# Weights of the modulation read by row blocks, and the edges of two projections reordered

## The edit

Modulation: a ring tile is now one block of 128 rows by 2048 columns (half of what the stage needs), and the four 512-column quarters go to four groups of 32 PSUM partitions; the sums over row blocks stay in two PSUM banks until the end, where each is copied and transposed. One fill of token transposes follows each tile from the tenth on. First projection: the first two token sums are made by ScalarE, and VectorE takes the token low parts ahead of the context's. Expert tail: the loads of the second projection's first tiles are asked for when GpSimd has asked for the last row; the last pair's GELU is taken in two; two VectorE products move ahead of the last dots; the first of those weight tiles is split into its high and low part in this stage, into memory that the down rows held. Buffers move accordingly.

```diff
@@ phase_modulation
-            ring.load_turn(sp, turn_of(e.io["w_ada"][0], slice(0, CG)), 0)
-            for c in range(1, ADA1):
-                ring.load_turn(sp, turn_of(e.io["w_ada"][0], slice(c * CG, (c + 1) * CG)), c)
+            for i in range(TILES):
+                k, half = divmod(i, HALVES)
+                ring.load(sp, i % SLOTS, e.io["w_ada"][0][k * P:(k + 1) * P, half * D:(half + 1) * D].rearrange("p (j n) -> p j n", n=CG), i // SLOTS)
...
+            for half in range(HALVES):
+                dve.wait_ge(ring.used, TILES - HALVES + half + 1)
+                dve.tensor_copy(cond_rows[:, half], ps[:, half]).then_inc(rows_out, 1)
...
-            for c in range(ADA1):
-                if c >= 2:
-                    pe.wait_ge(rows_out, c - 1)
-                for s in range(SLOTS):
-                    ring.arrived(pe, s, c)
-                    for kk in range(TILE_K):
-                        k = s * TILE_K + kk
-                        at = slice(kk * TILE_M, (kk + 1) * TILE_M)
-                        mm = pe.matmul(ps[at, c % 2], cond_wide[:, k], ring.tile[:, s, kk], start=(s == 0), stop=(s == SLOTS - 1),
-                                       tile_position=(0, kk * TILE_M))
-                    mm.then_inc(ring.used, 1)
-                if c == 0:
-                    pe.wait_ge(part_ready, 1)
-                else:
-                    turn_rows(c - 1)
-                for k in fills_after(c):
+            for i in range(TILES):
+                k, half = divmod(i, HALVES)
+                ring.arrived(pe, i % SLOTS, i // SLOTS)
+                for j in range(QUARTERS):
+                    at = slice(j * TILE_M, (j + 1) * TILE_M)
+                    mm = pe.matmul(ps[at, half], cond_wide[:, k], ring.tile[:, i % SLOTS, j], start=(k == 0), stop=(k == KB - 1),
+                                   tile_position=(0, j * TILE_M))
+                mm.then_inc(ring.used, 1)
+                f = i - X_FROM
+                if 0 <= f < KB:
...
-            turn_rows(ADA1 - 1)
+            for half in range(HALVES):
+                pe.wait_ge(rows_out, half + 1)
+                for i in range(CG // P):
+                    tr = pe.transpose(ps[:, 6 + half, i * P:(i + 1) * P], cond_rows[:, half, i * P:(i + 1) * P], e.ident[:])
+                tr.then_inc(cond_turned, 1)
@@ phase_projection
             def modulate_x(k):
-                act.wait_ge(x_summed, k + 1)
+                if k < BY_SCALAR:
+                    act.activation(x_sum(k), blocks(e.hT[:, k]), ACT.Identity, scale=e.scale1[:, k, 0:1], bias=e.ada[:, k, 0:1])
+                else:
+                    act.wait_ge(x_summed, k - BY_SCALAR + 1)
...
-            sum_x(0)
-            sum_x(1)
+            sum_x(BY_SCALAR)
             for k in range(KB):
-                if k + 2 < KB:
-                    sum_x(k + 2)
-                low_parts(k)
+                low_x(k)
+                if k % 2:
+                    for n in range(k + 2, min(k + 4, KB)):
+                        sum_x(n)
+                    low_ctx(k - 1)
+                    low_ctx(k)
@@ phase_peer
-            sp.wait_ge(dot_done, TB * PICKS - ROWS)
+            sp.wait_ge(all_asked, 1)
             load_tiles(sp, ring, turn_of(io["w_in_2"][0], slice(SECOND_CHUNKS[0], SECOND_CHUNKS[0] + CG)), base + N + N_KV)
...
+            pool.sem_inc(all_asked, 1)
             for f in range(FILLS_X):
                 pool.wait_ge(x2_ready, 1 + f + 1)
                 pool.tensor_tensor(part(e.x[:, 1], f), part(acc[:], f), part(final_g, f), ALU.mult).then_inc(xf_ready, 1)
+            e.split2.write_lo(pool, ring, next_tile, 0)
...
+                else:
+                    act.wait_ge(dot_done, first + 1)
+                    step(act.activation(gelu[:, first:first + 1], dots[:, first:first + 1], ACT.Gelu))
...
                     act.activation(diag[:, 2], e.ident[:], ACT.Copy, scale=share[:, first:first + 1]).then_inc(diag_ready, 1)
+                    act.wait_ge(dot_done, first + 2)
+                    step(act.activation(gelu[:, first + 1:first + 2], dots[:, first + 1:first + 2], ACT.Gelu))
...
             act.activation(var[:, :, 1], var[:, :, 1], ACT.Sqrt).then_inc(x2_root, 1)
+            act.wait_ge(dot_done, TB * PICKS)
+            e.split2.write_hi(act, ring, next_tile, 0)
...
             for G in range(GROUPS):
+                if G == GROUPS - 1:
+                    dve.wait_ge(even_added, GROUPS - 1)
+                    step(dve.tensor_tensor(acc[:], acc[:], gt2, ALU.mult))
+                    step(dve.tensor_tensor(e.x[:, 1], e.x[:, 1], acc[:], ALU.add))
...
-            dve.wait_ge(even_added, GROUPS - 1)
-            step(dve.tensor_tensor(acc[:], acc[:], gt2, ALU.mult))
-            step(dve.tensor_tensor(e.x[:, 1], e.x[:, 1], acc[:], ALU.add))
@@ phase_second_projection
-            for m in range(SLOTS_ALL + 1):
+            for m in range(1, SLOTS_ALL + 1):
                 split.write_lo(pool, ring, (m % SLOTS, base + m // SLOTS), m)
...
-            split.write_hi(act, ring, (0, base), 0)
```

More of the change, by code:

```diff
@@ L218, in phase_modulation @@
         rstd = sb("rstd", [P, 4])
-        part_sum = sb("part_sum", [P, 2])
         rows_in, x_in, ctx_in = sem("rows_in"), sem("x_in"), sem("ctx_in")
@@ L222, in phase_modulation @@
         squares, var_ready, root_ready, xn_ready = sem("squares"), sem("var_ready"), sem("root_ready"), sem("xn_ready")
-        part_ready, rows_out, cond_turned = sem("part_sum_ready"), sem("cond_rows_out"), sem("cond_turned")
+        rows_out, cond_turned = sem("cond_rows_out"), sem("cond_turned")
         x_turned, x_out, ada_ready = sem("x_turned"), sem("x_turned_out"), sem("ada_ready")
-        cond_rows = e.lat[:, 0, 0:2 * D]
-        ADA1 = 2 * D // CG
-        PER = CG // P
+        HALVES, QUARTERS = 2, D // CG
+        ADA1, TILES = HALVES * KB // SLOTS, HALVES * KB
+        cond_rows = e.lat[:, 0, 0:HALVES * CG].rearrange("p (h n) -> p h n", h=HALVES)
+        assert QUARTERS == TILE_K and QUARTERS * TILE_M == P
         normed = [xn[:, 0], xn[:, 1], raw[:, 0], raw[:, 1]]
-        X_FROM = 2
-        fills_after = lambda c: range((c - X_FROM) * 3, min((c - X_FROM + 1) * 3, KB)) if c >= X_FROM else ()
+        X_FROM = 10
         block = ctx.enter_context(nc.Block())
@@ L298, in _ @@
-            dve.wait_ge(cond_turned, ADA1)
-            step(dve.tensor_tensor(e.ada[:], ps[:, 6, 0:4 * KB].rearrange("p (n v) -> p n v", v=2),
-                                   e.cols_a[:, 0:2 * KB].unsqueeze(2).to_broadcast([P, 2 * KB, 2]), ALU.add))
+            dve.wait_ge(squares, 4)
+            dve.tensor_scalar(rstd[:], ss[:], 1.0 / D, EPS, ALU.mult, ALU.add).then_inc(var_ready, 1)
+            dve.wait_ge(root_ready, 1)
+            step(dve.reciprocal(rstd[:], rstd[:]))
+            for j, t in enumerate((e.x[:, 0], e.x[:, 1], raw[:, 0], raw[:, 1])):
+                dve.tensor_scalar(normed[j], t, rstd[:, j:j + 1], None, ALU.mult).then_inc(xn_ready, 1)
@@ new lines, in _ @@
+            for half in range(HALVES):
+                dve.wait_ge(ring.used, TILES - HALVES + half + 1)
+                dve.tensor_copy(cond_rows[:, half], ps[:, half]).then_inc(rows_out, 1)
+            for half in range(HALVES):
+                n = slice(half * KB, (half + 1) * KB)
+                dve.wait_ge(cond_turned, half + 1)
+                step(dve.tensor_tensor(e.ada[:, n].rearrange("p (j i) v -> p j i v", j=QUARTERS),
+                                       ps[:, 6 + half].rearrange("p (i j m) -> p j i m", j=QUARTERS, m=TILE_M)[:, :, :, 0:2],
+                                       e.cols_a[:, n].rearrange("p (j i) -> p j i", j=QUARTERS).unsqueeze(3).to_broadcast([P, QUARTERS, CG // P, 2]), ALU.add))
@@ L313, in _ @@
             pe.wait_ge(cols_ready, 1)
[L315 to L321, removed]
-                if c >= 2:
-                    pe.wait_ge(rows_out, c - 1)
-                for s in range(SLOTS):
-                    ring.arrived(pe, s, c)
-                    for kk in range(TILE_K):
-                        k = s * TILE_K + kk
-                        at = slice(kk * TILE_M, (kk + 1) * TILE_M)
-                        mm = pe.matmul(ps[at, c % 2], cond_wide[:, k], ring.tile[:, s, kk], start=(s == 0), stop=(s == SLOTS - 1),
-                                       tile_position=(0, kk * TILE_M))
-                    mm.then_inc(ring.used, 1)
-                if c == 0:
-                    pe.wait_ge(part_ready, 1)
-                else:
-                    turn_rows(c - 1)
-                for k in fills_after(c):
-                    if k == 0:
+            for i in range(TILES):
[8 more added lines that the diff above has]
+                if 0 <= f < KB:
+                    if f == 0:
@@ L338, in _ @@
                         pe.wait_ge(xn_ready, 4)
-                    if k >= 2:
-                        pe.wait_ge(x_out, k - 1)
+                    if f >= 2:
+                        pe.wait_ge(x_out, f - 1)
```

(37 more changed lines are left out.)

## The program it belongs to

```python
# start of block 1: modulation of the tokens, then the wide projection
sh1, sc1, gt1, sh2, sc2, gt2 = split(silu(c) @ w_ada + b_ada, 6)      # w_ada 2048 x 12288
h   = rmsnorm(x, norm1_g) * (1 + sc1) + sh1     # the same for ctx with silu(c_ctx)
qkv = h @ w_in
...
# end of block 1: 128 experts per token (8 heads x 16), rows gathered by index
act = gelu(einsum('thkd,td->thk', expert_down[eid], tb))
y   = einsum('thk,thkd->td', softmax_weight * act, expert_up[eid])
x   = rmsnorm(x + gt2 * y, final_g)
# start of block 2
proj = rms_norm(x, g_pre) @ w_in_2              # w_in_2 2048 x 19472
```

## Baseline

| what | before |
|---|---|
| time, median of 3 runs | 3534.8 us |
| profiled execution: time / span | 3532.2 us / 3530.4 us |
| mean granted TensorE clock | 0.908 |
| PE / POOL / DVE / ACT busy | 84% / 68% / 53% / 32% |
| w_ada, first loads asked | 0.75 us |
| barrier behind the modulation, first load after it | 104.99 us |
| loads of the second projection's first four tiles asked from | 2323.37 us |
| barrier behind the expert stage, first load after it | 2374.78 us |

### Profiler output for the unedited kernel

One profiled execution on the slowest core, in us unless ns is written; L12 is line 12 of the kernel. 1 busy time (PEld: TensorE's weight loads), 2 busy tenths in 40 slices (PEclk: granted clock), 3 DMA queues, 4 the chain that ended last, 5 costly groups with the idle time before them and its releaser, 6 DMA issues. The chain is left out here.

```text
span 3530.4 us, 31266 instructions
## 1 busy us (share of the span) xinstructions
PE 2953.9 (84%) x11470; PEld 2091.8 (59%) x11470; DVE 1869.9 (53%) x2361; ACT 1138.8 (32%) x1835; POOL 2396.6 (68%) x1133
## 2 busy tenths in 40 slices
PE   6899999999976676755556765659999999999999
PEld 2687878888853333322122322228888888888887
DVE  1776465532557787868888787751127521111121
ACT  2522355444421111111121111124445344444443
POOL 0344575578946675757678667748767688888887
PEclk7899999999998888877778887769999999999999
DMA  9899753355669999999999999975545355666554
GB/s 390 293 350 350 250 167 126 119 183 188 238 258 426 425 427 425 427 425 427 415 427 427 425 427 422 427 299 194 175 148 197 134 177 191 214 203 203 191 191 167
DMA packets 318276, 1018.99 MB, mean 289 GB/s; under 512 B 21912, under 2 KB 26612, under 8 KB 250796
## 3 DMA queue, kind: packets, MB, share of 16 engines
q1 hardware_dynamic: 241152, 475.59, 38.2%
q0 software_dynamic: 73728, 536.90, 36.1%
q10 hardware_dynamic: 3244, 4.51, 0.3%
HBM read 1012.71 MB, written 4.23 MB: 288 GB/s over the span
## 5 line engine op out<-in xcount | busy, mean ns | idle before, releaser
L668 POOL TENSOR_TENSOR block_weights_lo<-weight_ring,block_weights_hi 128x1024 fp32r<-128x1024 f32 x608 | 1482.8, 2447 | 620.0 <-ACT block_weights_hi L661 513.1
L1747 PE MATMUL banks<-up_rows,pick_diagonal 128*128 128x512 f32 x1024 | 687.7, 834 | 477.3 <-DMA up_rows<-peer_up,picked_experts 420.7
L661 ACT ACTIVATE block_weights_hi<-weight_ring 128x1024 fp32r<-128x1024 f32 x608 | 641.2, 1059 | 967.8 <-PE banks L2776 316.2
L1747 PEld LDWEIGHTS banks<-up_rows,pick_diagonal 128*128 128x128 f32 x1024 | 265.6, 272 | 867.0 <-issue 778.3
L1656 POOL DMA_INDIRECT up_rows<-peer_up,picked_experts x256 | 475.3, 1856 | 337.0 <-DVE expert_sum L1974 114.6
L2014 DVE CUSTOM_DVE_ANT_0 down_rows<-down_rows,h_tokens 128x2048 f32<-128x2048 f32 x256 | 584.5, 2291 | 215.6 <-DMA down_rows<-peer_down,picked_experts 210.7
L1648 POOL DMA_INDIRECT down_rows<-peer_down,picked_experts x256 | 431.5, 1685 | 115.1 <-issue 78.1
L1974 DVE SCALAR_TENSOR_TENSOR expert_sum<-up_rows,pick_share,expert_sum 128x2048 f32<-128x2048 f32 x125 | 293.9, 2352 | 51.7 <-ACT pick_share L1855 44.6
L1852 ACT ACTIVATE pick_gelu<-pick_dots 128x2 f32<-128x2 f32 x128 | 26.0, 203 | 880.8 <-DVE pick_dots L2014 880.6
L2219 PE MATMUL banks<-block_weights_hi,h_T_hi 128*128 128x512 f32 x704 | 282.7, 402 | 6.5 <-POOL block_weights_lo L668 6.5
L2221 PE MATMUL banks<-block_weights_hi,h_T_lo 128*128 128x512 f32 x704 | 275.6, 391 | 0.0
(11 more groups left out here) (490 smaller groups left out, 4464.3 us busy)
## 6 DMA issues: line engine op xcount, KB each, us to landing
weight_ring<-w_in SPq DMA_DIRECT2D x232, 1024.0 KB, 4.8
cond_ring<-w_ada SPq DMA_DIRECT2D x128, 512.0 KB, 6.1
weight_ring<-w_ada SPq DMA_DIRECT2D x32, 1024.0 KB, 9.0
weight_ring<-w_out SPq DMA_DIRECT2D x32, 1024.0 KB, 4.9
weight_ring<-peer_query SPq DMA_DIRECT2D x16, 1024.0 KB, 18.5
weight_ring<-w_ret_out SPq DMA_DIRECT2D x8, 1024.0 KB, 5.0
weight_ring<-w_mlstm_out SPq DMA_DIRECT2D x8, 1024.0 KB, 4.8
weight_ring<-w_mem_kv SPq DMA_DIRECT2D x8, 1024.0 KB, 15.9
```

What stands on the lines that cost most here:

```text
L661: act.activation(self.hi[:, self.place(slot, h)], ring.tile[:, slot, h * self.HALF:(h + 1) * self.HALF], ACT.Copy).then_inc(self.hi_ready, 1)
L668: pool.tensor_tensor(self.lo[:, at], ring.tile[:, slot, h * self.HALF:(h + 1) * self.HALF], self.hi[:, at], ALU.subtract).then_inc(ring.us ...
L1747: mm = pe.matmul(ps[:, 4 + b], diag[:, G % 2], up[:, p % ROWS, b * CG:(b + 1) * CG], start=(G % PER_TB == 0), stop=(G % PER_TB == PER_TB - ...
```

## A guess before measuring

The prediction took the weight stream as the first stage's limit and the projection behind it as PE-bound. Gains of 6 + 1 + 2.5 + 3.5 + 2.5 = 15.5 us gave 3520 us, range 3511 to 3528.

## Timing with the edit

The kernel needs nearly the same time, 0.26% less.

The changed kernel takes 3525.4 us (median of 20 runs), against 3534.9 us before (20 runs beside them): a ratio of 0.9974, 95% interval 0.9968 to 0.9981, so 9.5 us less. The prediction was 3520 us, range 3511 to 3528.

The account below looks back on a forecast made before the run.

Parts of the forecast that it names:

- The weight stream: First stage: w_ada in whole row blocks reaches 427 GB/s, 2.46 us a tile; 28 tiles give back about 6 us.
- the end of the stage: End of the first stage: it loses a row product and an extra copy, about 1 us.
- The strongest way to slower: First stage: TensorE stays at low clock, 20 us lost against 9 gained, about 3546 us; slower given 0.05.
- The first token sums on ScalarE: First projection: with two sums moved off VectorE, the first product starts about 2.5 us sooner relative to the stage.
- The expert tail up to the last token factor: Expert tail: later loads return some of VectorE's 3.86 us wait, split GELU starts last products earlier; together about 3.5 us.
- The next tile split ahead of the barrier: Second projection's start: about 3.5 us from the early split, less 1 us for VectorE beside busy GpSimd: 2.5 us.
- The three parts behind that stage: First projection's start, expert tail and early tile split: forecast gains of 2.5, 3.5 and 2.5 us.

## Afterwards

### Why the prediction was right on the time and wrong on two terms

**The cause of the outcome.** Most of the gain of 9.5 us (ratio 0.9974, interval 0.9968 to 0.9981), and all of it that timed runs can tell from nothing, comes from the first stage, which now reads w_ada by row blocks. With that stage alone changed the kernel took 3526.2 us against 3535.5 us, 9.3 us less (5.3 to 12.0); with everything else of the change and the old stage it took 3532.5 against 3533.2 us, ratio 1.000 (0.9991 to 1.0009). In the traces of the stage alone and of the whole change the barrier behind it comes 6.5 and 6.2 us earlier. The timed gain of the stage alone is larger, and its interval holds both; one execution of the old stage among the traces had its barrier another 1.2 us later.

**The weight stream, forecast 6 us plus 1 us for the end of the stage: 5.05 and 1.1 us.** This step was right. The forecast was that the stream sets the stage's time and would run at the pace of the 8 KB expert rows, 2.46 us a tile. It ran at 2.44 us a tile, and the last tile was used at 93.54 instead of 98.59 us, 5.05 us; the end of the stage, from that tile to the barrier, fell from 6.40 to 5.30 us, 1.1 us. Both named causes acted. With the quarters of a row interleaved so that only 2 KB lie together, the pace went back to 2.56 us and the last tile to 96.83 us, so the 8 KB pieces gave 3.3 us. The other 1.8 us go with the rest of the new stage, in which no tile waits for TensorE's transposes for long; a second execution of the old stage, 1.5 us slower to its last tile, makes this share uncertain. "DMA: Bandwidth & Descriptors" of the Trainium skill, section "Why small descriptors are slow (HBM only)", gives a fixed overhead of about three cycles for each packet at 32 bytes a cycle. An estimate from that page is 4 times 67 cycles for four pieces of 2 KB against 259 for one of 8 KB, 3.4% less; the traces show 4.6% less (2.56 to 2.44 us). They agree in direction and roughly in size, and the measurement decides.

**The strongest way to slower, TensorE at its low clock with a fill (four transposes of tokens) behind every tile: it did not come.** A product pass fell from 1.93 to 1.06 us behind the second fill and was 1.06 or 1.07 us until the fills were done; from 46 to 84 us the granted clock was 0.99, and TensorE waited about 0.8 us for most tiles. In the five microseconds before that the clock was at the low level (0.50) with TensorE busy throughout, and the ring held that lag.

**The first token sums on ScalarE, forecast 2.5 us: 0.9 us.** From the barrier to the first product it took 6.47 us before and 5.59 us after, and 5.57 us with the old first stage. The step that failed is the assumption that the low parts of the tokens (h_T_lo, made by VectorE), once the sums are on ScalarE, would run freely. The two of them took 2.90 us from 101.38 us, where one takes 0.41 us when GpSimd is idle, and ended only behind GpSimd's two subtractions (98.97 to 103.66 us). Part of the wait moved from the sums to the low parts, and the one sum that VectorE still makes in front of them took 2.55 us where it takes 0.40 beside an idle GpSimd. In both kernels the first product follows the end of GpSimd's subtractions, by 1.67 us before and by 0.77 us after; that difference is the whole gain. "GPSIMD Engine Reference" of the Trainium skill, section "1. Specifications", lists SBUF interfaces shared with VectorE, with contention for VectorE instructions in a two-port mode or with two SBUF inputs. The low parts have two such inputs, and the trace agrees for them; the sum reads one tensor, and no run here shows in which mode it went.

**The expert tail up to the last token factor (pre_rstd, the scale of the last tokens), forecast 3.5 us: 3.0 to 4.0 us in the traces.** This step was right in size. With the next weights asked for later and two products of VectorE moved in front of the last dots, its wait of 3.86 us for down rows was gone; no run tells the two apart. The divided GELU let the first of the last two products start at 2340.20 instead of 2347.78 us. Of the 4.0 us, 1.0 us is a lower clock at these products in the profile of before (6.41 us for eight of them, against 5.40 us in a second trace of the same tail).

**The next tile split ahead of the barrier, forecast 2.5 us won: 1.2 us lost.** This step had the wrong sign. It won what was forecast: the first product came 0.05 instead of 3.79 us behind the barrier, 3.7 us against 3.5. Its cost was mis-sized: it counted 1 us for VectorE beside GpSimd and left out the barrier; VectorE's delay and the barrier's together cost 4.9 us. From the last token factor to the second projection's first product 14.24 us passed instead of 13.09. With the split put back behind the barrier it was 12.90 us, and with only GpSimd's low part put back 12.17 us, so GpSimd's subtractions are what costs. They stretched VectorE's last scalings (its last row 10.2 instead of 7.9 us behind the factor, 2.3 us), and they held the barrier until GpSimd's drain (its last record in front of the barrier) ended, 3.0 us behind VectorE's last row (barrier 3.9 instead of 1.3 us behind that row, 2.6 us).

**The sum.** Forecast 15.5 us, measured 9.5. The range held the time because it reached down to a gain of 7 us, which is what the first stage was to bring by itself. The three parts behind that stage were forecast at 8.5 us and come to 2.7 to 3.7 us in the traces (0.9, plus 3.0 to 4.0, less 1.2); timed without the new first stage they brought 0.8 us, with an interval from 3.2 us faster to 3.2 us slower. What they are worth is not settled more closely than that; that it is less than half of the 8.5 is.

### What to carry to other kernels

Where a stage is bound by its weight stream, cut tiles so that each row's piece is long in memory: 8 KB instead of 2 KB moved the same bytes in 4.6% less time here, at the price of another order of sums and of small loads that landed later. Work that is moved ahead of a barrier should go to an engine that has finished early; look in the trace at when that engine's drain ends, not only its last instruction. Before a gain is claimed for VectorE work beside a busy GpSimd, look up how long the same instruction takes beside a busy one and beside an idle one: here a subtraction of 128x256 with both inputs in SBUF took 0.41 us beside an idle GpSimd and two of them 2.90 us beside a busy one, while one of 128x512 that reads PSUM kept its 0.69 us.

### What was not expected of the hardware

GpSimd's drain ended 7.2 to 7.3 us behind the end that the profile gives for its last tensor operation, at the barrier behind the expert stage in every trace (2362.70 to 2370.0 us in the change; before it, 2363.62 to 2370.9 us, hidden there behind VectorE). Spans on GpSimd are rough, but VectorE's own rows were back at 0.74 us from 2363.78 us on. It is not so at every barrier: behind the first projection of the change GpSimd's drain ended with its last subtraction, both at 424.9 us. What sets the expert stage apart, in which GpSimd had also asked for the rows, is not shown.

The small loads in front of the stage suffered from the 8 KB pieces: the first instruction that needs them started at 14.08 us instead of 11.23, and at 11.07 with pieces of 2 KB in the same kernel otherwise; in the three other traces with 8 KB pieces it started at 13.58 to 13.67 us. It cost nothing that shows here, since the fifth tile was used at 26.38 us against 26.53.

The same 32 products behind the same pause took 3.84 us in one execution and 5.5 to 6.0 in six others, by the granted clock; 1.6 us of difference between the two profiles that the change does not explain. At the start of the expert stage another 1.6 us were lost in the profile of the change, where the granted clock was 0.61 in the first 5 us of the query products against 0.87 before. There too the change is not the cause: 48 of these products took 5.62 us before and in one of the experiments, and 7.2 to 7.4 us in three others.
